# Half of the gate and up products of an expert loop, from f32 to three fp32r products

## The diff under test

Depth chunks 0 to 3 of gate and up (J3 = 4) become three fp32r products each; chunks 4 to 7 stay f32 and come first. Gate and up are multiplied together, 512 columns at a time, where each was 256 columns before. ScalarE rounds the gate and up weights of these chunks into one buffer `gu_hi` and the turned rows into `xT_hi`; VectorE subtracts for `gu_lo` and `xT_lo` and copies the other four chunks into `xT_raw`. `gu_hi` is written again once the products of the expert before are done. On ScalarE and VectorE the rounding of the down weights of expert n moves from the end of step n to the start of step n+1. `gu_hi` takes the place of the norm's rows `lnrow` (both lie in `aqT`'s memory), and their loads move behind the loop. The last four steps are taken out of the loops of ScalarE and VectorE.

```diff
+            gu_hi = sb("gu_hi", [P, 2, J3, ED], F32R, at=over)
...
-                sb(f"over_gate_up{s}", [P, 4 * D], at=over)
+                gu_lo.append(sb(f"gu_lo{s}", [P, 2, KD, ED], F32R, at=over))
                 wd_lo.append(sb(f"wd_lo{s}", [P, KF * D], F32R, at=over))
...
-        xT = sb("xT", [P, 2, KD, P])
+        with ExitStack() as over:
+            xT_hi = sb("xT_hi", [P, J3, P], F32R, at=over)
+            xT_lo = sb("xT_lo", [P, J3, P], F32R, at=over)
+        xT = sb("xT", [P, 2 * J3 + KD - J3, P])
+        xT_raw = xT[:, 2 * J3:, :]
...
-            sp.dma_start(lnrow[:, 0, :], ln2_g[0:1, :].broadcast_to([P, D])).then_inc(ln_loaded, 16)
-            sp.dma_start(lnrow[:, 1, :], ln2_b[0:1, :].broadcast_to([P, D])).then_inc(ln_loaded, 16)
...
+            sp.dma_start(lnrow[:, 0, :], ln2_g[0:1, :].broadcast_to([P, D])).then_inc(ln_loaded, 16)
+            sp.dma_start(lnrow[:, 1, :], ln2_b[0:1, :].broadcast_to([P, D])).then_inc(ln_loaded, 16)
...
+            def gate_up_high(s, loaded, used):
+
+                act.wait_ge(gu_full[s], loaded)
+                if used is not None:
+                    act.wait_ge(gu_done, used)
+                act.activation(gu_hi[:], gate_up_weights(s)[:, :, 0:J3, :], ACT.Copy).then_inc(gu_hi_ready, 1)
+
+            def rows_high(n):
+                act.wait_ge(xt2_done, n + 1)
+                act.activation(xT_hi[:], ps[2][:, 0:J3 * P].rearrange("p (j n) -> p j n", n=P), ACT.Copy).then_inc(xt2_act, 1)
...
+            act.wait_ge(x1_ready, NT)
+            gate_up_high(0, 32, None)
...
-            def expert(i, u):
+            def expert(i, u, more=True):
+                first = isinstance(i, int)
+                if not first or u >= 1:
+                    act.wait_ge(y2_done, i + (VIRT + u - 1))
+                    act.wait_ge(w_full[(u - 1) % UNROLL], 4 * i + (16 if u >= 1 else 0))
+                    weights_high((u - 1) % UNROLL)
+                    turned(i + (VIRT + u - 1), u - 1)
                 silu_gate(i + (VIRT + u), u)
-                act.wait_ge(xt2_done, i + (u + 2))
-                act.activation(xT[:, (u + 1) % 2, 0:4, :], ps[2][:].rearrange("p (j n) -> p j n", n=P),
-                               ACT.Copy).then_inc(xt2_act, 1)
-                act.wait_ge(y2_done, i + (VIRT + u))
-                act.wait_ge(w_full[u], 12 * i + 48)
-                weights_high(u)
-                turned(i + (VIRT + u), u)
+                rows_high(i + (u + 1))
+                if more:
+                    gate_up_high((u + 1) % UNROLL, 8 * i + (32 if u < UNROLL - 1 else 64), i + (VIRT + u + 1))
 
             for u in range(UNROLL):
                 expert(0, u)
                 act.activation(x1[:, u, :], x1[:, u, :], ACT.Copy, scale=ALPHA).then_inc(x1_scaled, 1)
-            with act.Fori(UNROLL, n_steps, UNROLL) as i:
+            with act.Fori(UNROLL, n_steps - UNROLL, UNROLL) as i:
                 for u in range(UNROLL):
                     expert(i, u)
+            tail = act.snap(act.to_reg(n_steps - UNROLL), min_val=NE - UNROLL, max_val=MAXPASS * NE)
+            for u in range(UNROLL):
+                expert(tail, u, u < UNROLL - 1)
+            act.wait_ge(y2_done, n_steps + (VIRT - 1))
+            act.wait_ge(w_full[UNROLL - 1], 4 * n_steps)
+            weights_high(UNROLL - 1)
+            turned(n_steps + (VIRT - 1), UNROLL - 1)
...
+            def gate_up_split(n, u):
+
+                pe.wait_ge(h_ready, n - 1)
+                pe.wait_ge(gu_full[u], n * 8 + (32 - 8 * (VIRT + u)))
+                raw = gate_up_weights(u)
+                bank = ps[u % 2][:].rearrange("p (k n) -> p k n", n=ED)
+                for j in range(J3, KD):
+                    pe.matmul(bank, xT_raw[:, j - J3, :], raw[:, :, j, :], start=(j == J3), stop=False)
+                pe.wait_ge(xt2_dve, n - VIRT + 1)
+                pe.wait_ge(gu_lo_ready, n - VIRT + 1)
+                for j in range(J3):
+                    for k, (a, w) in enumerate(((xT_hi, gu_hi), (xT_hi, gu_lo[u]), (xT_lo, gu_hi))):
+                        mm = pe.matmul(bank, a[:, j, :], w[:, :, j, :], start=False, stop=(j == J3 - 1 and k == 2))
                 mm.then_inc(gu_done, 1)
...
-                pe.wait_ge(w_full[u], 12 * i + 48)
-                pe.wait_ge(xt2_act, i + (u + 1))
-                pe.wait_ge(xt2_dve, i + (u + 1))
-                gate_up(i + (VIRT + u), u, u, lambda j: xT[:, u % 2, j, :])
+                pe.wait_ge(xt_raw_ready, i + (u + 1))
+                gate_up_split(i + (VIRT + u), u)
...
+            def gate_up_low(s, n):
+
+                dve.wait_ge(gu_hi_ready, n + 1)
+                dve.tensor_tensor(gu_lo[s][:, :, 0:J3, :], gate_up_weights(s)[:, :, 0:J3, :], gu_hi[:].bitcast(F32),
+                                  ALU.subtract).then_inc(gu_lo_ready, 1)
+
+            def rows_low(n):
+                dve.wait_ge(xt2_done, n + 1)
+                dve.tensor_copy(xT_raw, ps[3][:, 0:(KD - J3) * P].rearrange("p (j n) -> p j n", n=P)).then_inc(xt_raw_ready, 1)
+                dve.wait_ge(xt_raw_ready, n + 1)
+                dve.wait_ge(xt2_act, n + 1)
+                dve.tensor_tensor(xT_lo[:], ps[2][:, 0:J3 * P].rearrange("p (j n) -> p j n", n=P), xT_hi[:].bitcast(F32),
+                                  ALU.subtract).then_inc(xt2_dve, 1)
...
+            gate_up_low(0, 0)
             gate_times_up(2, 2)
             slot_keys()
             gate_times_up(3, 3)
             turned_low(2, 2)
-            dve.wait_ge(xt2_done, 1)
-            dve.tensor_copy(xT[:, 0, 4:8, :], ps[3][:].rearrange("p (j n) -> p j n", n=P)).then_inc(xt2_dve, 1)
+            rows_low(0)
...
-            def expert(i, u):
+            def expert(i, u, more=True):
                 indices(i + (u + 2), u + 2)
                 col = slice(u + 3, u + 4) if isinstance(i, int) else bass.ds(i + (u + 3), 1)
                 one_hots(i + (u + 3), posr[:, :, col], u + 1)
+                if not isinstance(i, int) or u >= 1:
+                    weights_low((u - 1) % UNROLL, i + (u + 1))
+                    turned_low(i + (VIRT + u - 1), u - 1)
                 gate_times_up(i + (VIRT + u), u)
-                dve.wait_ge(xt2_done, i + (u + 2))
-                dve.tensor_copy(xT[:, (u + 1) % 2, 4:8, :],
-                                ps[3][:].rearrange("p (j n) -> p j n", n=P)).then_inc(xt2_dve, 1)
+                rows_low(i + (u + 1))
+                if more:
+                    gate_up_low((u + 1) % UNROLL, i + (u + 1))
                 if not isinstance(i, int) or u >= 1:
                     rows_out(i, u - 1)
-                weights_low(u, i + (u + 2))
-                turned_low(i + (VIRT + u), u)
 
             for u in range(UNROLL):
                 expert(0, u)
                 output_slots((u,))
-            with dve.Fori(UNROLL, n_steps, UNROLL) as i:
+            with dve.Fori(UNROLL, n_steps - UNROLL, UNROLL) as i:
                 for u in range(UNROLL):
                     expert(i, u)
+            tail = dve.snap(dve.to_reg(n_steps - UNROLL), min_val=NE - UNROLL, max_val=MAXPASS * NE)
+            for u in range(UNROLL):
+                expert(tail, u, u < UNROLL - 1)
+            weights_low(UNROLL - 1, n_steps + 1)
+            turned_low(n_steps + (VIRT - 1), UNROLL - 1)
             rows_out(n_steps, -1)
```

More of the change, by code:

```diff
@@ L36 @@
 UNROLL = 4
+J3 = 4
 OOB = 4096
@@ L167, in build @@
         with ExitStack() as over:
-            wd_lo = []
+            gu_lo, wd_lo = [], []
             for s in range(UNROLL):
-                sb(f"over_gate_up{s}", [P, 4 * D], at=over)
+                gu_lo.append(sb(f"gu_lo{s}", [P, 2, KD, ED], F32R, at=over))
                 wd_lo.append(sb(f"wd_lo{s}", [P, KF * D], F32R, at=over))
@@ L378, in build @@
         w_full = [sem(f"w_full{i}") for i in range(UNROLL)]
+        gu_full = [sem(f"gu_full{i}") for i in range(UNROLL)]
+        xt_raw_ready = sem("xt_raw_ready")
+        gu_hi_ready = sem("gu_hi_ready")
+        gu_lo_ready = sem("gu_lo_ready")
         y_stored = sem("y_stored")
@@ L396, in build @@
         yg = wx[:].rearrange("p a b d -> p (a b) d")
-        diag = xT[:].rearrange("p a j n -> p (a j) n")
+        diag = xT
         def pair_loaded(eng, m):
@@ L414, in slot_weights, with gate_up_weights @@
                     w[:, 4096:6144].rearrange("p (j n) -> p j n", j=KF))
+        def gate_up_weights(s):
+            return wx[:, s, 0:4, :].rearrange("p a n -> p (a n)").rearrange("p (k j n) -> p k j n", k=2, j=KD)
         def flat_weights(s):
@@ L422, in steps @@
             eng.wait_ge(route_ready, 1)
-            return eng.value_load(nit[0:1, 0:1], min_val=NE, max_val=MAXPASS * NE)
+            more = eng.value_load(nit[0:1, 0:1], min_val=0, max_val=(MAXPASS - 1) * NE)
+            return eng.snap(more + NE)
         def sync_tail(sp):
@@ L434, in load @@
                     sp.dma_start(dst, src[e] if isinstance(e, int) else src[bass.ds(e, 1)].rearrange("o p n -> (o p) n"))\
```

(13 more changed lines are left out.)

## The program it belongs to

```python
def expert_block(args):
    xb, gb = args
    h = jax.nn.silu(jnp.einsum('td,edf->tef', xb, w_gate)) * jnp.einsum('td,edf->tef', xb, w_up)
    return jnp.einsum('tef,efd->td', h * gb[:, :, None], w_down)
```

## Baseline

| | |
|---|---|
| time, median of 3 runs | 1300.1 us (1294.77 to 1301.52) |
| profiled execution: its own time | 1295.09 us |
| span of the profile | 1293.3 us |
| TensorE (PE) busy | 1193.7 us, 92% of the span |
| VectorE (DVE) busy | 745.7 us, 58% |
| ScalarE (ACT) busy | 361.2 us, 28% |
| DMA moved | 333.56 MB, mean 258 GB/s |
| chain that ended last: L656 (gate and up) | 34% of the span |
| chain that ended last: L679 (down) | 14% |

### Its profile

One profiled execution on the slowest core, in us unless ns is written; L12 is line 12 of the kernel. 1 busy time (PEld: TensorE's weight loads), 2 busy tenths in 40 slices (PEclk: granted clock), 3 DMA queues, 4 the chain that ended last, 5 costly groups with the idle time before them and its releaser, 6 DMA issues.

```text
span 1293.3 us, 15809 instructions
## 1 busy us (share of the span) xinstructions
PE 1193.7 (92%) x5520; PEld 898.9 (70%) x5522; DVE 745.7 (58%) x1249; ACT 361.2 (28%) x557; POOL 129.3 (10%) x129
## 2 busy tenths in 40 slices
PE   2799999987989999999999999999999999999493
PEld 2453446655544587788888888888888888888341
DVE  4568966655435774965555555555555555555317
ACT  0223321235530122322222222222222222222221
POOL 0000000000000011520000000000000000000270
PEclk9799999998999999999999999999999999999798
DMA  9990353125020346899999999999999999995393
GB/s 349 371 388 3 90 82 106 66 80 213 1 98 17 146 178 237 291 345 360 363 358 350 364 362 345 354 353 362 370 340 359 359 352 354 359 371 187 111 394 128
DMA packets 77527, 333.56 MB, mean 258 GB/s; under 512 B 14600, under 2 KB 16520, under 8 KB 52536
## 3 DMA queue, kind: packets, MB, share of 16 engines
q1 hardware_dynamic: 58104, 291.05, 61.9%
q0 software_dynamic: 14112, 33.58, 6.9%
q10 hardware_dynamic: 5280, 8.53, 2.0%
HBM read 310.56 MB, written 40.39 MB: 271 GB/s over the span
## 4 chain that ended last, share of the span: by engine, by line
PE 84%; DVE 6%; issue 3%; DMA 3%; ACT 2%; another core or an unknown queue 1%; ACTq 0%; SPq 0%; POOL 0%; DVEq 0%; POOLq 0%
PE ps L656 34%; PE ps L679 14%; PE ps L1348 9%; PE ps L1356 5%; PE ps L1555 4%; PE ps L707 4%; PE ps L1419 2%; PE ps L717 2%; DMA ring<-in_w_ada 2%; PE ps L1525 2%; PE ps L1376 1%; PE ps L665 1%; PE ps L1506 1%; DVE acc L983 1%
## 5 line engine op out<-in xcount | busy, mean ns | idle before, releaser
L656 PE MATMUL ps<-wx,xT 128*128 128x256 f32 x2048 | 457.8, 382 | 1.1 <-DVE xT L952 1.0
L656 PEld LDWEIGHTS ps<-wx,xT 128*128 128x128 f32 x2048 | 383.9, 190 | 51.0 <-issue 1.3
L797 DVE TENSOR_TENSOR wd_lo<-wx,wd_hi 128x2048 fp32r<-128x2048 f32 x65 | 149.0, 2292 | 38.4 <-ACT wd_hi L568 36.2
L568 ACT ACTIVATE wd_hi<-wx 128x2048 fp32r<-128x2048 f32 x64 | 122.3, 1911 | 137.3 <-PE ps L679 137.3
L518 POOL DMA_INDIRECT xg<-u_rows,idx x66 | 65.8, 997 | 639.7 <-DVE idx L917 639.4
L577 ACT ACTIVATE hs<-ps 128x256 f32<-128x256 f32 x68 | 26.2, 385 | 353.4 <-PE ps L656 331.0
L943 DVE TENSOR_TENSOR yrow<-ps,vg 128x512 f32<-128x512 f32 x64 | 44.2, 691 | 132.5 <-PE ps L679 132.5
L679 PE MATMUL ps<-wd_hi,hT_hi 128*128 128x512 f32 x272 | 112.5, 414 | 8.6 <-DVE hT_lo L802 8.6
L1348 PE MATMUL ps<-uT,ring 128*128 128x512 f32 x272 | 120.2, 602 | 0.0
L791 DVE TENSOR_TENSOR hs<-hs,ps 128x256 f32<-128x256 f32 x68 | 28.6, 421 | 146.3 <-ACT hs L577 146.3
L679 PE MATMUL ps<-wd_hi,hT_lo 128*128 128x512 f32 x272 | 107.9, 397 | 0.0
(11 more groups left out here) (281 smaller groups left out, 1385.6 us busy)
## 6 DMA issues: line engine op xcount, KB each, us to landing
wx<-in_w_gate SPq DMA_DIRECT2D x64, 1024.0 KB, 8.1
wx<-in_w_up SPq DMA_DIRECT2D x64, 1024.0 KB, 11.0
wx<-in_w_down SPq DMA_DIRECT2D x64, 1024.0 KB, 8.0
expert_rows<-yrow SPq DMA_DIRECT2D x64, 512.0 KB
ring<-in_w_ada SPq DMA_DIRECT2D x7, 2048.0 KB, 13.8
ring<-in_w_in SPq DMA_DIRECT2D x6, 2048.0 KB, 15.9
vg<-in_w_ada SPq DMA_DIRECT2D x2, 2048.0 KB, 12.8
fk<-in_w_ada SPq DMA_DIRECT2D x2, 2048.0 KB, 14.7
```

Of the source, the lines that this page charges most:

```text
L568: act.activation(wd_hi[:], flat_weights(s)[2], ACT.Copy).then_inc(wd_hi_ready, 1)
L656: mm = pe.matmul(ps[u % 2][:, k * ED:(k + 1) * ED], lhs(j), w[:, j, :], start=(j == 0), stop=(j == KD - 1))
L797: dve.tensor_tensor(wd_lo[s][:], w, wd_hi[:].bitcast(F32), ALU.subtract).then_inc(wd_ready, 1)
```

## Expected

TensorE was taken to set the loop's pace, with VectorE and then DMA limiting the shortened step to 10.35 us. About 38 us saved over 60 steps, less 12 and 2 to 3 us, gave 1277 us, range 1260 to 1296.

## Measured

Change in run time: -2.4%.

The kernel after the change takes 1265.3 us (median of 4 runs, 1264.49 to 1267.87), against 1297.43 us for the kernel before (median of 4, 1292.51 to 1301.52). The ratio is 0.9757, 95% interval 0.9715 to 0.9799: 2.4% faster, 32 us.

A forecast was written before the change was run, and what follows sets the result against it.

The forecast's parts named there:

- TensorE sets the pace of the loop: Loop over the 64 experts: TensorE busy the whole stretch from 900 to 1000 us, one step lasting 10.98 us.
- Gate and up fall from 7.15 to 6.3 us, a step by 0.88: TensorE in the loop: 32 records of 0.2235 us become 8 f32 and 12 fp32r records; step about 10.1 us.
- VectorE's chain takes about 10.3 us, so a step takes 10.2: Loop: about 3 us more VectorE work per step, its serial chain ending just where the down products start.
- The DMA engines need 10.5 us for the bytes of a step, partly hidden, so 10.35 us: Loop: same bytes in less time need 0.96 x 10.98 us; weights loaded ahead hide part; 60 steps save about 38 us.
- The first four steps lose 12 us, the start and the end 2 to 3 us: First four steps, VectorE already full, grow 3 us each; first rounding and later loads of norm's rows cost the rest.
- The sum was 23 us: Whole kernel: about 38 us saved over 60 steps, less 12 us in the first four and 2 to 3 us more.
- two limits that do not hold at 10.28 us: Loop step: VectorE's chain at about 10.3 us (step 10.2), and DMA at 10.5 us, partly hidden, so 10.35 us.
- That 0.63 us: Saving per loop step implied by taking 10.35 us, after the DMA limit, against 10.98 us before.

## Review

### Why the prediction was right in sum and off in its terms

The main cause of the measured gain is the shorter TensorE work per expert: gate and up take 6.28 us instead of 6.99 us, so one of the loop's steps takes 10.28 us instead of 10.97 us, and over 56 of them the traces show 38.8 us saved. With the f32 products kept at full width and no rounding, a step took 10.93 us and the kernel 1295.24 us; with all of the rounding kept and only the products put back to f32, a step took the same and the kernel 1307.52 us. So the fp32r form gives nearly all of it.

Point by point, the prediction said:

- *TensorE sets the pace of the loop.* Right. It stays busy all through the loop after the change, and the step changes by as much as its gate and up do.

- *Gate and up fall from 7.15 to 6.3 us, a step by 0.88.* The 6.3 was right (6.28 us); the 7.15 was mis-sized, and with it the saving, which is 0.71 us. (The sum's own terms, 7.15 less 3.5 + 2.75, give 0.85 to 0.90 us and not 0.88 us exactly.) The timeline of the kernel before shows it (start us, us, operation):

```profile
908.81 7.15 PE L656 MATMUL ps<-wx,xT 128*128 128x256 f32 x32
...
915.80 1.05 PE L707 MATMUL ps<-ident,xg 128*128 128x128 f32 x8
```

The group of 32 records is busy for 7.15 us, but the turn of the rows begins 6.99 us after it started. Records on TensorE overlap, and the busy time of a group includes the end of its last record, which the next group covers. The distance from start to start is the price: 6.99 / 32 = 0.218 us, not 457.8 / 2048 = 0.2235. In the f32 form at full width a chunk costs two records of about 0.43 us, against three products of 0.23 us: 0.17 us for each of four chunks, 0.68 us, and the measured difference between the two steps was 10.93 - 10.28 = 0.65 us. The Trainium skill's page "FP8 and Floating Point Precision" (TensorE Precision Notes) says that true FP32 takes four passes through the array; an estimate by that, with one pass for each fp32r product, is a quarter of the chunk's time saved by three of them. The rows agree roughly: 0.86 against 0.69 us saves 20%.

- *VectorE's chain takes about 10.3 us, so a step takes 10.2.* Wrong: this limit was not there. In the kernel after, VectorE's last work for the down products ends 0.6 us before they start. With a third of the fp32r products left out and fewer bytes loaded, the steps averaged 9.57 us with the same work on VectorE, so its own limit is no higher than about 9.6 us.

- *The DMA engines need 10.5 us for the bytes of a step, partly hidden, so 10.35 us.* As a floor it was put a little too high: the kernel after kept 10.28 us for 56 steps, one of which (10.72 us) waited for a row gather. The sum, 0.96 of a step of 10.98 us, assumed that the rate of a busy engine is fixed. It was not: 355 GB/s at a share of 0.96 before, 380 GB/s at 0.99 after, which is 355 / 0.96 = 370 against 380 / 0.99 = 384 GB/s per busy time. But it was right that the transfers come next. With about 0.92 us less TensorE work per step the kernel took 1266.82 us, no less, and its steps grew from 9.74 to 10.53 us, which fits weights loaded ahead running out; with the gate and up loads halved besides, it took 1225.36 us. Why those late steps are longer than the 10.28 us in which the kernel after moves the same bytes is not shown.

- *The first four steps lose 12 us, the start and the end 2 to 3 us.* The traces show 3.0 us up to the first gather of the loop, 6.2 us over the next seven gathers and 2.3 us after the loop, 11.5 us in place of about 15. Between 505 and 600 us TensorE now waits 11.7 us in all for VectorE's low part of `h`, and before not at all. The 6.2 us are a net figure: with the rounding kept and the products in f32, this stretch took 92.5 us against 79.2 us without rounding, so the rounding costs 13.3 us there, the new order of work gives back 4 us (79.2 against 83.3 us before), and the shorter products 3 us (89.6 against 92.5 us). The 2.3 us at the end are there without the rounding as well (97.6 us against 93.7 from the last row gather on), so they belong to the other edits (the loads of the norm's rows behind the loop, the steps taken out of the loops); which of them was not separated.

The sum was 23 us by terms that erred both ways: TensorE's saving was put 0.17 us per step too high, and two limits that do not hold at 10.28 us took it down to 0.63 us; the measured 0.69 us per step and a smaller loss at the start make it 27 us between the profiled executions and 32 us between the medians. That 0.63 us came so near to 0.69 us is luck: the two errors nearly cancel.

### What to carry to other kernels

Price overlapping matrix products by the distance from one start to the next, over the whole group up to the start of the following one, and not by a group's busy time. Work that is added to an engine with slack is free only in the stretches where it has slack: the same rounding cost nothing in the loop and, in the traces, about 17 us ahead of it and in its first steps, where VectorE was already full. Before shortening the bottleneck again, see what is next by shortening it further in a trial: here the next 0.92 us per step brought nothing, since the transfers were then waited for.

### What the runs showed of the hardware

VectorE and GpSimd held each other up. In two of the first four steps of the kernel after, the 2.29 us subtraction took 3.58 us beside GpSimd's additions (timeline, start us, us, operation):

```profile
526.17 2.39 POOL L555 TENSOR_TENSOR acc<-acc,vg 128x1024 f32<-128x1024 f32 x1
...
527.14 3.58 DVE L850 TENSOR_TENSOR gu_lo<-wx,gu_hi 128x2048 fp32r<-128x2048 f32 x1
...
528.64 4.31 POOL L557 TENSOR_TENSOR acc<-acc,fk 128x1024 f32<-128x1024 f32 x1
```

GpSimd's first operation ends at 526.17 + 2.39 = 528.56 us; VectorE's, with two inputs from SBUF, started at 527.14 and ends 2.16 us after that, at 530.72; GpSimd's second, begun at 528.64, takes 4.31 us, where it took 2.9 us in the other two steps. The Trainium skill's page "SBUF — State Buffer" (Who interferes with whom) says that a VectorE instruction with two SBUF inputs contends with a GpSimd instruction that reads SBUF, since its second input comes through a read interface that the two share, and it calls such sharing an exclusive lock; the three rows agree. It adds 1.3 us to the rounding in each of these two steps.

The row gathers became longer as well, from 1.0 to 2.9 us (lines of the two pages, before and after):

```profile
L518 POOL DMA_INDIRECT xg<-u_rows,idx x66 | 65.8, 997 | 639.7 <-DVE idx L917 639.4
...
L531 POOL DMA_INDIRECT xg<-u_rows,idx x66 | 189.5, 2871 | 489.1 <-DVE idx L979 486.3
```

In the loop a gather now starts at 902.54 us, within the subtraction for `wd_lo` (902.33 to 904.62 us), and ends 0.86 us behind it, at 905.48 us. In the kernel before it started after that subtraction was over. It costs nothing here: TensorE waited for one gather between 570 and 1160 us.

In the first steps TensorE also stood idle while it waited for VectorE, and its granted clock fell (timeline, start us, us, operation, and idle time before it; then windows: PE, PEld, DVE, ACT, POOL busy; granted clock, DMA share, GB/s):

```profile
525.62 0.80 PE L729 MATMUL ps<-wd_hi,hT_hi 128*128 128x512 f32 x1 [6.03 <-DVE hT_lo L864]
...
527.07 0.63 PE L729 MATMUL ps<-wd_hi,hT_hi 128*128 128x512 f32 x1
...
527.50 0.63 PE L729 MATMUL ps<-wd_lo,hT_hi 128*128 128x512 f32 x1
```

```profile
520.00:522.00 2.00, 0.00 (x0) 0.00 (x0) 1.97 (x2) 2.00 (x3) 0.78 (x1) 1.00 0.00 0
522.00:524.00 2.00, 0.00 (x0) 0.00 (x0) 1.93 (x5) 0.97 (x2) 0.80 (x1) 0.82 0.00 0
524.00:526.00 2.00, 0.38 (x1) 0.38 (x2) 2.00 (x4) 0.00 (x0) 2.00 (x1) 0.50 0.00 0
526.00:528.00 2.00, 2.00 (x6) 1.52 (x6) 1.97 (x3) 0.00 (x0) 1.97 (x2) 0.50 0.41 90
528.00:530.00 2.00, 2.00 (x6) 1.57 (x5) 2.00 (x1) 0.00 (x0) 1.92 (x2) 0.50 0.17 68
530.00:535.00 5.00, 5.00 (x20) 2.85 (x19) 4.82 (x8) 2.18 (x2) 2.95 (x1) 0.99 0.65 211
```

It was without work from about 519.6 to 525.6 us; the clock stands at 0.50, the lower of its two levels (1.2 GHz), from 524 us, stays there through the first 4 us of the down products, and is back at the higher level (2.4 GHz) from about 530 us. The down products followed each other there at 0.43 us instead of 0.23 us, so the pause cost about 2 us beyond itself.
